# Sharing the remainder of the weight split between VectorE and GpSimd, with one semaphore per ring slot

### Which function is being tuned?

```python
def first_block(x, mem, ...):
    proj = rmsnorm(x, g_mix) @ w_in                 # 2048 x 9808
    y_a = dsa_branch(...) @ w_dsa_o
    y_b = moba_branch(...) @ w_moba_o
    x = x + (sigmoid(gl_a) * y_a + sigmoid(gl_b) * y_b) @ w_out
    x = x + mem_cross_attn(rmsnorm(x, g_mem_q), rmsnorm(mem, g_mem_kv), w_mem_q, w_mem_kv, w_mem_o)
    x = x + square(relu(rmsnorm(x, g_ff) @ w_ff1)) @ w_ff2      # 2048 x 8192 x 2048
    return rmsnorm(x, g_final)

def second_block(x, ...):
    # _hybrid_mixer: h @ w_in, RMS norm per head, compressed key blocks (_compress), attention, @ w_out
    x = x + _hybrid_mixer(_rms_norm(x, attn_norm), w_in, ...)
    h = _rms_norm(x, ffn_norm)
    return x + (silu(h @ w_gate) * (h @ w_up)) @ w_down         # 2048 x 5632 x 2048
```

### What was edited?

GpSimd computes the remainder of the groups in ring slots 0 and 2, and in chunks marked `busy` (qn, kc, ks, kw, fg and the compression, all at the head of the second block) also of slot 1; VectorE computes the others. `lo_ready` becomes four semaphores, one per slot, since two engines now count. VectorE's remainders stand two groups ahead of the visited group, with one extra place (`early`) in the exits of some chunks; the places in the head norm, the row norms and the block sums are gone. GpSimd's remainder is a `tensor_tensor` subtraction on the same operands. The waits of GpSimd ahead of its first distance part are dropped.

```diff
@@ -582,7 +582,8 @@
         x_landed = [sem(f"x_landed{m}") for m in range(4)]
         gmix_landed, small_landed, mem_landed, gain_landed = map(sem, ("gmix_landed", "small_landed", "mem_landed", "gain_landed"))
         w_landed = [sem(f"w_landed{i}") for i in range(RING)]
-        hi_ready, lo_ready, group_done = sem("hi_ready"), sem("lo_ready"), sem("group_done")
+        hi_ready, group_done = sem("hi_ready"), sem("group_done")
+        lo_ready = [sem(f"lo_ready{i}") for i in range(RING)]
         chunk_out = [sem("chunk_out0"), sem("chunk_out1")]
         aux_done = sem("aux_done")
         aux_out = [sem("aux_out0"), sem("aux_out1")]
@@ -620,6 +621,16 @@
                 return [((0, n1), w[0, rows, col:col + n1], "c"), ((n1, c["n"]), w[0, rows, col2:col2 + c["n"] - n1], "c")]
             return [((0, c["n"]), w[0, rows, cols], "c")]
 
+        def by_vector(g):
+
+
+            return g % RING == 3 or (g % RING == 1 and not groups[g]["chunk"].get("busy"))
+
+        def rest(engine, g):
+
+            s, w = g % RING, groups[g]["width"]
+            return engine.tensor_tensor(wlo[:, s, 0:w], raw[:, s, 0:w], whi[:, s, 0:w].bitcast(F32), ALU.subtract)
+
         def walk(eng, visit, name):
             for items, reps, per in segments:
                 if reps == 1:
@@ -658,7 +669,7 @@
                     g, s = what["g"], what["g"] % RING
 
                     if g >= RING:
-                        wait(sp, lo_ready, g - RING + 1, turn.g)
+                        wait(sp, lo_ready[s], g // RING, turn.lo)
                     c = what["chunk"]
                     for (lo, hi), src, mode in weights(c, what["i"], turn):
                         if mode == "l":
@@ -748,15 +759,12 @@
                         else:
                             step(ins)
 
-            past = [0]
-
             def visit(kind, what, turn):
-                if kind == "G":
-                    past[0] = what["g"] + 1
+                if kind == "G" and not by_vector(what["g"]):
+
+                    wait(pool, hi_ready, what["g"] + 1, turn.g)
+                    rest(nc.gpsimd, what["g"]).then_inc(lo_ready[what["g"] % RING], 1)
                 elif kind == "distances":
-                    if what["part"] == 0:
-                        wait(pool, lo_ready, past[0])
-                        wait(pool, group_done, past[0])
                     distances(what["part"])
 
             walk(pool, visit, "pool")
@@ -879,7 +887,7 @@
                     wait(pe, chunk_out[par], c["c"] // 2, turn.c2)
                 for j in what["need_j"]:
                     wait(pe, aux_out[j % 2], j // 2 + 1, turn.j2)
-                wait(pe, lo_ready, g + 1, turn.g)
+                wait(pe, lo_ready[s], g // RING + 1, turn.lo)
                 hi, lo = act[c["src"]]
                 if c["kind"] == "cmp":
 
@@ -1016,7 +1024,7 @@
 
         @block.vector
         def _(dve):
-            n, base, xs, rests, seen = [0], [0], [0], [0], [-1]
+            n, base, xs, taken = [0], [0], [0], set()
             v_e = nc.vector
 
             def step(ins):
@@ -1036,18 +1044,17 @@
                     step(v_e.scalar_tensor_tensor(t1, t1, -0.5, ms, ALU.mult, ALU.mult))
                     step(v_e.scalar_tensor_tensor(to if i == 2 else y, t1, 1.5, y, ALU.add, ALU.mult))
 
-            def rest_to(last, turn):
-
-                while rests[0] <= min(last, len(groups) - 1):
-                    g = rests[0]
-                    s, w = g % RING, groups[g]["width"]
+            def rest_once(g, turn):
+
+                if g < len(groups) and by_vector(g) and g not in taken:
+                    taken.add(g)
                     wait(dve, hi_ready, g + 1, turn.g)
-                    v_e.tensor_tensor(wlo[:, s, 0:w], raw[:, s, 0:w], whi[:, s, 0:w].bitcast(F32), ALU.subtract).then_inc(lo_ready, 1)
-                    rests[0] += 1
-
-            def ahead(more=0):
-
-                rest_to(seen[0] + 3 + more, Turn())
+                    rest(v_e, g).then_inc(lo_ready[g % RING], 1)
+
+            def early(c):
+
+                for g in (c["end"] + 2, c["end"] + 3):
+                    rest_once(g, Turn())
 
             def rope(v, heads, half, tr, last):
 
@@ -1070,9 +1077,7 @@
                     v = stage[:, s, t, 0:heads * HD]
                     step(v_e.tensor_tensor(sq, v, v, ALU.mult))
                     step(v_e.tensor_reduce(s_("hss", heads * t, heads * t + heads), sq.rearrange("p (h d) -> p h d", h=heads), AX.X, ALU.add))
-                ahead(2)
                 rsqrt(s_("hrstd", 0, NT * heads), s_("hss", 0, NT * heads), NT * heads, HD)
-                ahead(3)
                 v = stage[:, s, :, 0:heads * HD].rearrange("p t (h d) -> p t h d", h=heads)
                 r = s_("hrstd", 0, NT * heads).rearrange("p (t h) -> p t h", t=NT).unsqueeze(3).broadcast_to([P, NT, heads, HD])
                 v_e.tensor_tensor(v, v, r, ALU.mult).then_inc(rows_ready, 1)
@@ -1138,7 +1143,7 @@
                         scaled([val["va"][:, t, c["off"]:c["off"] + c["n"] - own] for t in range(NT)], 0, c["n"] - own, final=False)
                     scaled([stage[:, s, t, 0:own] for t in range(NT)], c["n"] - own, c["n"])
                     if ev != "plain":
-                        ahead(1)
+                        early(c)
                         wait(dve, out_sem, out_n)
                     if ev == "cq":
                         for t in range(NT):
@@ -1328,8 +1333,9 @@
 
             def visit(kind, what, turn):
                 if kind == "G":
-                    seen[0] = what["g"]
-                    rest_to(what["g"] + (2 if what["g"] else 1), turn)
+
+                    for g in (1, 2) if what["g"] == 0 else (what["g"] + 2,):
+                        rest_once(g, turn)
                 elif kind == "gates":
 
                     gt = s_("gate")
@@ -1360,8 +1366,6 @@
 
                         ga, gf = (gains[:, G_ROWS[x]:G_ROWS[x] + KT] for x in ("attn_norm_2", "g_final"))
                         step(v_e.tensor_tensor(ga, ga, gf, ALU.mult))
-                    elif what["which"] == 0:
-                        rest_to(0, turn)
                 elif kind == "T":
                     wait(dve, aux_done, what["j"] + 1, turn.j2 * 2)
                     turned(what, turn)
@@ -1415,7 +1419,6 @@
                 elif kind == "rstd":
                     of, name = what["of"], what["name"]
 
-                    ahead()
                     dve.wait_ge(squared, what["sums"])
                     ss = s_("ss2" if of == "x2" else "ss")
                     step(v_e.tensor_reduce(s_("rm", 0, 2), ss.rearrange("p (t m) -> p t m", t=NT), AX.X, ALU.add))
@@ -1455,16 +1456,13 @@
 
                     chained = sum(kind == "T" for kind, _ in items)
                     start = n[0]
-                    assert rests[0] == seen[0] + 3
                     with dve.Fori(0, reps) as i:
                         base[0] = i * chained
                         for kind, what in items:
                             visit(kind, what, Turn(i, per))
                     assert n[0] - start == chained
-                    assert rests[0] == seen[0] + 3
                     n[0] += chained * (reps - 1)
                     base[0] = 0
-                    rests[0] += per["g"] * (reps - 1)
 
 
 SMALL_LOADS = 17
```

### What did one profiled run look like?

How to read it: one execution, slowest core, us unless ns; L and a number is a source line. 1 busy time by engine, 2 the same in 40 slices (tenths; PEclk the granted TensorE clock), 3 DMA queues, 4 the chain that set the end, 5 groups by cost and what they waited for, 6 DMA issues and landing times.

```text
span 2699.3 us, 33835 instructions
## 1 busy us (share of the span) xinstructions
PE 2657.9 (98%) x12280; PEld 2204.4 (82%) x12280; DVE 1785.9 (66%) x2651; ACT 1072.2 (40%) x1269; POOL 7.9 (0%) x43
## 2 busy tenths in 40 slices
PE   8999999999999999999999998999999999999998
PEld 7978888888878888888888777887888888888887
DVE  7678775576776656655665878898755555555555
ACT  4333344534343333333333433433343343444342
POOL 0000000000000000000000000000000000000000
PEclk9999999999999999999999998999999999999999
DMA  6545556555545555555555455444465555555554
GB/s 220 182 156 165 155 164 218 194 181 189 173 146 188 188 199 180 187 194 186 193 187 202 156 172 163 145 140 133 147 198 188 186 187 193 191 191 192 188 191 159
DMA packets 262080, 483.60 MB, mean 179 GB/s; under 512 B 17706, under 2 KB 38372, under 8 KB 261604
## 3 DMA queue, kind: packets, MB, share of 16 engines
q1 hardware_dynamic: 261956, 482.37, 54.6%
q10 hardware_dynamic: 32, 0.01, 0.0%
HBM read 480.22 MB, written 2.10 MB: 179 GB/s over the span
## 4 chain that ended last, share of the span: by engine, by line
PE 93%; DVE 5%; DMA 1%; issue 1%; ACT 0%; DVEq 0%; SPq 0%; ACTq 0%
PE bank L899 29%; PE bank L901 29%; PE bank L900 29%; PE bank L967 2%; DVE w_split L1045 2%; PE bank L930 1%; PE bank L998 1%; PE bank L983 1%; PE bank L1000 0%; PE bank L977 0%; DMA w_raw<-in_cmp_w_v 0%; PE bank L935 0%; DVE stage L1130 0%; DVE small L1072 0%; DVE scratch L1071 0%
## 5 line engine op out<-in xcount | busy, mean ns | idle before, releaser
L782 ACT ACTIVATE w_split<-w_raw 128x1024 fp32r<-128x1024 f32 (+2 forms) x920 | 959.9, 1046 | 1373.3 <-PE bank L901 1308.2
L1045 DVE TENSOR_TENSOR w_split<-w_raw,w_split 128x1024 fp32r<-128x1024 f32 (+2 forms) x920 | 1084.0, 1202 | 224.4 <-ACT w_split L782 221.9
L899 PE MATMUL bank<-w_split,act_a_hi 128*128 128x512 f32 (+2 forms) x2400 | 947.2, 395 | 10.1 <-DVE w_split L1045 9.1
L901 PE MATMUL bank<-w_split,act_a_lo 128*128 128x512 f32 (+2 forms) x2400 | 927.2, 386 | 0.0
L900 PE MATMUL bank<-w_split,act_a_hi 128*128 128x512 f32 (+2 forms) x2400 | 925.8, 386 | 0.0
L899 PEld LDWEIGHTS bank<-w_split,act_a_hi 128*128 128x128 f32 x2400 | 453.5, 189 | 97.6 <-DVE w_split L1045 7.1
L901 PEld LDWEIGHTS bank<-w_split,act_a_lo 128*128 128x128 f32 x2400 | 452.7, 189 | 89.2
L900 PEld LDWEIGHTS bank<-w_split,act_a_hi 128*128 128x128 f32 x2400 | 453.8, 189 | 82.9
L899 PE MATMUL bank<-w_split,act_b_hi 128*128 128x512 f32 x1248 | 490.8, 393 | 3.2 <-issue 2.9
L901 PE MATMUL bank<-w_split,act_b_lo 128*128 128x512 f32 x1248 | 486.3, 390 | 0.0
L900 PE MATMUL bank<-w_split,act_b_hi 128*128 128x512 f32 x1248 | 485.9, 389 | 0.0
(11 more groups left out here) (181 smaller groups left out, 926.0 us busy)
## 6 DMA issues: line engine op xcount, KB each, us to landing
w_raw<-in_w_ff SPq DMA_DIRECT2D x256, 512.0 KB, 4.4
w_raw<-in_w_in SPq DMA_DIRECT2D x208, 512.0 KB, 3.6
w_raw<-in_w_gate SPq DMA_DIRECT2D x88, 512.0 KB, 4.3
w_raw<-in_w_up SPq DMA_DIRECT2D x88, 512.0 KB, 4.6
w_raw<-in_w_down SPq DMA_DIRECT2D x88, 512.0 KB, 4.6
w_raw<-in_w_out SPq DMA_DIRECT2D x64, 512.0 KB, 4.0
w_raw<-in_w_in SPq DMA_DIRECT2D x24, 368.0 KB, 3.6
w_raw<-in_w_dsa_o SPq DMA_DIRECT2D x16, 512.0 KB, 4.8
```

Of the source, the lines that this page charges most:

```text
L782: nc.scalar.activation(whi[:, s, 0:w], raw[:, s, 0:w], ACT.Copy).then_inc(hi_ready, 1)
L899: pe.matmul(o, hi[:, cols], rhs_hi, start=k == 0, stop=False)
L901: ins = pe.matmul(o, lo[:, cols], rhs_hi, start=False, stop=k == c["kt"] - 1)
L1045: v_e.tensor_tensor(wlo[:, s, 0:w], raw[:, s, 0:w], whi[:, s, 0:w].bitcast(F32), ALU.subtract).then_inc(lo_ready, 1)
```

### What were the times without the change?

| | before |
|---|---|
| median of 3 runs | 2701.03 us (2699.89 to 2702.11) |
| the profiled execution: its time, its span | 2701.03 us, 2699.3 us |
| TensorE busy (PE) | 2657.9 us, 98% |
| VectorE busy (DVE) | 1785.9 us, 66% |
| of that the remainder `wlo` (L1045), 920 times | 1084.0 us, 1202 ns each |
| ScalarE busy (ACT) | 1072.2 us, 40% |
| GpSimd busy (POOL) | 7.9 us, 0% |
| the chain that ended last | PE 93%, DVE 5%, DMA 1% |
| HBM traffic | 483.6 MB, 179 GB/s |

### Did it help?

Run time went up by 1.5%.

The changed kernel takes 2743.02 us (median of 4 runs, 2739.81 to 2747.97) against 2701.23 us for the kernel before (2699.89 to 2702.11). The ratio is 1.0153, 95% interval 1.0139 to 1.0168: slower by 41.8 us.

A forecast was written before the change was run, and what follows sets the result against it. The prediction took TensorE to bound the kernel nearly everywhere, with VectorE starving it from 1545 to 1700 us. Of 28 us at stake there it expected about 11 back: 2701 - 11 = 2690 us, range 2672 to 2712.

The forecast's parts named there:

- Where the change acts: Only 1545 to 1700 us can pay, where VectorE starves TensorE; from 800 to 1510 us moving the remainder buys nothing.
- GpSimd's price: A full-size remainder on GpSimd, 1024 elements with two inputs, was estimated at 2.1 to 2.6 us.
- Three of these in four groups: In busy chunks, three of four remainders on GpSimd were said to fit barely in 8.0 us.
- the fear that GpSimd itself limits in the compression chunk: In the compression chunk groups pass faster, so GpSimd was expected to limit there; no separate size given.
- The sum: Of 28 us at stake from 1545 to 1700 us, about 11 come back: 2701 - 11 = 2690 us.
- 11 us of relief for VectorE: Taking 920 remainders of 1.2 us off VectorE in part was expected to bring about 11 us back.
- The rival: VectorE's two-input SBUF operations wait while GpSimd reads, lengthening head norm and block sums; ends near 2715 us, chance 0.2.
- What the rule said: The Trainium skill says such VectorE instructions contend with a GpSimd instruction that reads SBUF; no run had shown it yet.
- TensorE's clock: From 1545 to 1700 us, granted clock of 0.99, 0.94 and 0.86 costs some 9 us more of TensorE's busy time.

### Why was the prediction wrong?

It forecast 2690 us, 11 us faster, with 2672 to 2712 as the range; the kernel takes 2743.02 us, 41.8 us slower. The main cause: while GpSimd's remainder reads SBUF, VectorE's instructions with two inputs in SBUF wait until it ends. With GpSimd filling zeros in place of its subtraction, in the same order of work, the kernel took 2682.43 us, so the reading costs about 60.6 us; with useless GpSimd reads added to the kernel before, that kernel went from 2701.45 to 2773.34 us.

1. *Where the change acts.* It was said that moving the remainder buys nothing where TensorE is always busy, and that only the stretch from 1545 to 1700 us, where VectorE is short, can pay. The place was found, the sign was not: from 800 to 1510 us TensorE is busy 709.74 of 710 us after the change too, although VectorE's full-size remainders there lengthened from 1219 to 1473 ns, and 36 of the 41.8 us were lost between 1545 and 1875 us. With VectorE keeping all remainders of the second block's `w_in`, compression and `w_out`, which lie there, the kernel took 2712.95 us.

2. *GpSimd's price.* It was put at 2.1 to 2.6 us for a full group, and measured 2451 ns, waits included. Three of these in four groups were said to fit barely, in 8.0 us; that sum was wrong, as four groups at the predicted 2.66 us leave 10.6 us (and 160 of the 3209 matmuls behind the 2.66 us are transposes that belong to no group). TensorE waited for GpSimd 3.8 us in all as the profile has it, so the fear that GpSimd itself limits in the compression chunk was of little weight: the longest wait there, 5.6 us, has no releaser in the profile and ends 0.1 us after a remainder of VectorE. The Trainium skill (GPSIMD Engine Reference, section 3.1 Elementwise — side-by-side cycle accounting) measures a two-input addition on GpSimd at 1.96 times VectorE's time; 2451 against 1219 ns is a ratio of 2.01, so this trace agrees.

3. *The sum: here it failed.* The forecast was 2701 us less 11 us of relief for VectorE, with no term for the waits between the two engines; those were left to a rival outcome with a chance of 0.2. The relief was sized too low, and the missing term was larger than all of it. The runs, each set against the one before it, give the terms: the new order of the remainders alone costs 5.8 us (2707.27 us with all of them on VectorE, against 2701.45); taking 474 of the 920 remainders off VectorE gives back 24.8 us (2682.43 us with fills), which net of the order is 19.0 us where 11 were expected; the reads cost 60.6 us. 5.8 - 24.8 + 60.6 = 41.6 us, which is the whole loss because each term is the difference to the run before it. The split between relief and reads leans on fills that last 2.14 us a group instead of 2.45, and which still lengthen one-input instructions; they also put zeros into part of what TensorE multiplies, and whether that touches its granted clock is not shown. Between 1545 and 1875 us the clock cost 20 us in the changed kernel and 3 with the fills, so at most 17 of the 60.6 us could come from that.

4. *The rival.* That rival named the mechanism, that VectorE's two-input instructions wait while GpSimd reads, but put the time at 2715 us, from the head norm and the block sums. What it missed is how little work it takes to be caught: a row norm is a chain of instructions on 2 columns, about 0.16 us each, and any of them with two inputs can wait for all that is left of a 2.4 us read. In the trace one took 2.27 us and ended when GpSimd's remainder did, and three such waits lengthened one norm by about 6.3 us, ahead of a wait of TensorE of 8.9 us; a multiplication on two columns in the softmax went from 161 to 528 ns in the mean. The waits of TensorE for the head norm rose from 6.9 to 17.4 us. With the fills VectorE is busy 1279.9 us for the same 2177 instructions that are recorded at 1483.6 us in the changed kernel: about 204 us of VectorE's busy time there is waiting for the reads, 112 us of it in its own 426 full-size remainders (631.9 against 519.9 us), and most of it hid behind TensorE, as the kernel lost some 60.6 us to it.

5. *What the rule said.* The Trainium skill (SBUF — State Buffer, section Who interferes with whom) states that a VectorE instruction with two SBUF inputs contends with a GpSimd instruction that reads SBUF, not with one that only writes it. These runs agree on both sides: squares on 512 columns took 688 ns alone, 1763 ns beside GpSimd's remainder, 689 ns beside its fills.

6. *TensorE's clock.* The 9 us that the granted clock cost were counted among what could come back. They grew to 20 us between 1545 and 1875 us (granted 0.90 to 0.96 in the mean of a stretch, between the two levels of 1.2 and 2.4 GHz), as TensorE stood idle longer: right after its wait of 8.9 us matmuls of 512 columns started 0.43 us apart, and 0.23 us apart ahead of it. With the fills the clock there was 0.97 to 1.00.

### What carries over to other kernels?

Before moving work from VectorE to GpSimd, list VectorE's instructions in that stretch by where their inputs lie: those with two inputs in SBUF wait for a GpSimd instruction that reads SBUF, however short they are (0.16 us became up to 2.27 us), while reductions (686 ns) and those that take one of two inputs from PSUM (685 ns) kept their lengths. One-input scalings from SBUF to SBUF lengthened too, even beside fills that read nothing (287 to 510 ns). A chain of tiny two-input instructions beside long GpSimd reads is the bad case: here relieving VectorE was worth some 25 us and the waits cost some 61. A busy time that falls is no proof of relief, since waits inside instructions count as busy and the chain behind them gets longer.

### What did the runs show that was not expected?

The one-input scaling from SBUF to SBUF (40 times 128 columns in the softmax) went from 287 to 557 ns beside GpSimd's remainder and stayed at 510 ns beside fills that read nothing, while two-input instructions were untouched by the fills: beside writes alone one kind waits and the other does not. The Trainium skill (SBUF — State Buffer, section Who interferes with whom) states that copies, casts and `tensor_scalar` can enter a two-port mode, under conditions on their operands, and then can contend with GpSimd. These numbers agree: undisturbed, the scaling took 287 ns on 128 columns and 348 on 256, 0.48 ns for each further column, where the maximum over the same tile took 286 and 408, 0.95 ns for each.

With all remainders on VectorE, taking their places out of the norms raised TensorE's waits for them from 9.1 to 21.9 us, yet the kernel lost only 5.8 us. Part of it came back at the head norm, which no longer has remainders inside it: TensorE's waits there fell from 6.9 to 2.5 us.
